# Down projection: a fourth group of seven products in the first chunk pair, activation sums made mid-group, chunk 0 added into the output buffer

**Trace summary.** One profiled execution on the slowest core, in us unless ns is written; L12 is line 12 of the kernel. 1 busy time (PEld: TensorE's weight loads), 2 busy tenths in 40 slices (PEclk: granted clock), 3 DMA queues, 4 the chain that ended last, 5 costly groups with the idle time before them and its releaser, 6 DMA issues.

```text
span 1625.0 us, 22106 instructions
## 1 busy us (share of the span) xinstructions
PE 1612.2 (99%) x7184; PEld 1330.5 (82%) x7184; DVE 1155.4 (71%) x1532; ACT 887.3 (55%) x1116; POOL 179.3 (11%) x373
## 2 busy tenths in 40 slices
PE   9999999999999999999999999999999999999997
PEld 7888888888888888888888888888888888888886
DVE  5687787876566576665665757676766777899886
ACT  6755555554444444444445655666566565555553
POOL 2633255252000000000000000000000000000000
PEclk9999999999999999999999999999999999999998
DMA  8967566677666766676666577777777777656563
GB/s 280 298 219 245 178 194 200 209 229 217 202 195 193 243 214 196 205 232 209 225 218 210 153 223 203 221 218 217 216 217 219 220 207 223 212 200 236 192 208 139
DMA packets 203692, 346.76 MB, mean 213 GB/s; under 512 B 28952, under 2 KB 45161, under 8 KB 203113
## 3 DMA queue, kind: packets, MB, share of 16 engines
q1 hardware_dynamic: 190281, 335.65, 65.5%
q0 software_dynamic: 10240, 9.46, 2.0%
q10 hardware_dynamic: 3104, 0.80, 0.2%
HBM read 318.02 MB, written 2.10 MB: 197 GB/s over the span
## 4 chain that ended last, share of the span: by engine, by line
PE 97%; DVE 1%; DMA 1%; POOL 0%; issue 0%; ACT 0%; SPq 0%; DVEq 0%; ACTq 0%; POOLq 0%
PE PS L2016 16%; PE PS L2018 16%; PE PS L2017 16%; PE PS L2079 6%; PE PS L2081 6%; PE PS L2080 6%; PE PS L2352 3%; PE PS L2351 3%; PE PS L2350 3%; PE PS L2235 3%; PE PS L2237 3%; PE PS L2236 3%; PE PS L2337 1%; PE PS L2336 1%; PE PS L2335 1%; PE PS L2091 1%
## 5 line engine op out<-in xcount | busy, mean ns | idle before, releaser
L1280 DVE TENSOR_TENSOR w_lo<-raw,w_hi 128x1024 fp32r<-128x1024 f32 x336 | 408.8, 1223 | 295.9 <-ACT w_hi L782 294.8
L782 ACT ACTIVATE w_hi<-raw 128x1024 fp32r<-128x1024 f32 x336 | 353.8, 1058 | 312.5 <-PE PS L2018 258.3
L2016 PE MATMUL PS<-w_hi,hT_hi 128*128 128x512 f32 x1056 | 411.8, 390 | 0.0
L2018 PE MATMUL PS<-w_hi,hT_lo 128*128 128x512 f32 x1056 | 410.9, 389 | 0.0
L2017 PE MATMUL PS<-w_lo,hT_hi 128*128 128x512 f32 x1056 | 410.8, 389 | 0.0
L2016 PEld LDWEIGHTS PS<-w_hi,hT_hi 128*128 128x128 f32 x1056 | 198.2, 188 | 43.5 <-issue 2.7
L2018 PEld LDWEIGHTS PS<-w_hi,hT_lo 128*128 128x128 f32 x1056 | 198.2, 188 | 41.4
L2017 PEld LDWEIGHTS PS<-w_lo,hT_hi 128*128 128x128 f32 x1056 | 198.2, 188 | 40.9
L1391 DVE TENSOR_TENSOR w_lo<-raw,w_hi 128x1024 fp32r<-128x1024 f32 x129 | 156.0, 1219 | 75.7 <-ACT w_hi L864 75.4
L864 ACT ACTIVATE w_hi<-raw 128x1024 fp32r<-128x1024 f32 x129 | 135.8, 1059 | 102.6 <-PE PS L2081 68.6
L2079 PE MATMUL PS<-w_hi,hT_hi 128*128 128x512 f32 x336 | 132.1, 393 | 0.2 <-DVE w_lo L1391 0.2
(11 more groups left out here) (283 smaller groups left out, 2419.3 us busy)
## 6 DMA issues: line engine op xcount, KB each, us to landing
raw<-in_w_up_dram SPq DMA_DIRECT2D x176, 512.0 KB, 4.0
raw<-in_w_in_dram SPq DMA_DIRECT2D x98, 512.0 KB, 4.1
raw<-in_w_gate_dram SPq DMA_DIRECT2D x96, 512.0 KB, 4.6
raw<-in_w_down_dram SPq DMA_DIRECT2D x88, 512.0 KB, 4.4
raw<-in_w_mem_kv_dram SPq DMA_DIRECT2D x32, 512.0 KB, 5.6
raw<-in_w_o_dram SPq DMA_DIRECT2D x32, 512.0 KB, 4.1
up_moved<-up_stage SPq DMA_DIRECT2D x352, 32.0 KB, 2.8
raw<-in_w_conv_out_dram SPq DMA_DIRECT2D x16, 512.0 KB, 3.8
```

What stands on the lines that cost most here:

```text
L782: nc.scalar.activation(w_hi[i % RING][:], raw[i % RING][:], ACT.Copy).then_inc(hi_ready, inc)
L1280: nc.vector.tensor_tensor(w_lo[i % RING][:], raw[i % RING][:], w_hi[i % RING][:].bitcast(F32), ALU.subtract).then_inc(lo_ready, inc)
L2016: nc.tensor.matmul(o, a_hi, b_hi, start=first, stop=False)
L2018: last = nc.tensor.matmul(o, a_lo, b_hi, start=False, stop=last_k)
```

**Starting point.**

- time, median of 3 runs: 1626.21 us (1626.05 to 1626.75)
- time of the profiled execution: 1626.76 us
- its span: 1625.0 us
- TensorE matmul busy: 1612.2 us (99%)
- VectorE busy: 1155.4 us (71%)
- ScalarE busy: 887.3 us (55%)
- chain that ended last: PE 97%, DVE 1%, DMA 1%

**Computes.**

```python
h = rmsnorm(x, g_ffn_pre[l])
u = causal_dwconv(h @ w_up[l], ffn_conv_w[l])
gate, val = jnp.split(u, 2, axis=-1)
x = x + rmsnorm((jax.nn.silu(gate) * val) @ w_down[l], g_ffn_post[l])
```

**Change tried.** The first pair gets four groups where it had three. `BETWEEN` is gone: its blocks, and others, become inner blocks of the groups or the group itself; `PRE[0]` has ten blocks where it had twelve, `POST[0]` two where it had four. The activation sums of groups 1 to 3 are made in `PRE[0]` and inside groups 1 and 2 (before: in `BETWEEN` and in `PRE[1]`). `add(0)` writes to the output buffer and not to the accumulator bank, chunk 0 is squared and scaled from there, and TensorE waits for `added` and not for `down_y` before `PRE[1]`.

```diff
@@ -23,7 +23,7 @@
 SQ = 32
 WARM = 6
 PLAIN = 1
-QUADS = (3, 4)
+QUADS = (4, 4)
 def build_block_kernel(nc, x, mem, g_mix_pre, w_in, w_gate, b_gate, conv_w, w_conv_out,
@@ -381,13 +381,13 @@
         def value_block(j, b):
             return value_conv[:, bass.ds(BPC * j + b, 1), :].rearrange("p a t -> p (a t)")
-        PRE = ([(0, i) for i in range(6, 18)], [(2, i) for i in range(8, 12)])
-        INNER = (([(1, i) for i in range(6, 10)], [(0, 20), (0, 21), (1, 10), (1, 11)], [(1, i) for i in range(14, 18)]),
+        PRE = ([(0, i) for i in range(8, 18)], [(2, i) for i in range(8, 12)])
+        INNER = (([(1, i) for i in range(8, 12)], [(0, 18), (0, 19), (1, 12), (1, 13)], [(0, 20), (0, 21), (1, 14), (1, 15)],
+                  [(1, i) for i in range(16, 20)]),
                  ([(3, i) for i in range(8, 12)], [(2, i) for i in range(12, 16)], [(3, i) for i in range(12, 16)],
                   [(2, 16), (2, 17), (3, 16), (3, 17)]))
-        BETWEEN = (([(0, 18), (0, 19)], [(1, 12), (1, 13)], []), ([], [], [], []))
-        POST = ([(1, i) for i in range(18, 22)], [(2, i) for i in range(18, 22)] + [(3, i) for i in range(18, 22)])
-        FIRST = {(0, 6), (1, 6), (2, 8), (3, 8)}
+        POST = ([(1, 20), (1, 21)], [(2, i) for i in range(18, 22)] + [(3, i) for i in range(18, 22)])
+        FIRST = {(0, 8), (1, 8), (2, 8), (3, 8)}
         unit, at_group = {}, {}
         loads, freed = [], {}
         u = dve_at = 0
@@ -409,11 +409,6 @@
                 for b, du in ((s1, 1), (s4, 4), (s7, 7), (s9, 9)):
                     unit[b] = u + du
                 u, dve_at = u + G_UNITS, dve_at + 15
-                for b in BETWEEN[p][f]:
-                    unit[b] = u
-                    loads.append(b)
-                    freed[b] = (dve_at, 0, u + 1)
-                    u, dve_at = u + 1, dve_at + 1
             for b in POST[p]:
                 unit[b] = u
                 loads.append(b)
@@ -648,7 +643,7 @@
                     move_squares(NUP - 1, 0, k)
                 elif 5 <= k < 5 + P // SQ:
                     move_squares(NUP - 1, 1, k - 5)
-                if k == 34:
+                if k == 30:
                     sp.wait_ge(block_done, N_DN)
                     sp.dma_start(g_last[:], g_ffn_post[0, :].partition_broadcast(P)).then_inc(glast_in, 16)
@@ -1189,7 +1184,7 @@
                 act.wait_ge(added, (1, 2, 4)[c])
                 for t in range(NT):
                     act.wait_ge(down_sq, AHEAD + NT * c + t)
-                    nc.scalar.activation(y_chunk(c, t), C_bank(c, t), ACT.Square,
+                    nc.scalar.activation((Q5, Q7)[t] if c == 0 else y_chunk(c, t), y_chunk(c, t) if c == 0 else C_bank(c, t), ACT.Square,
                                          accum_out=sq_part2[:, t, c:c + 1]).then_inc(down_sq, 1)
             def down_hi(n, src):
@@ -1220,16 +1215,16 @@
                 if p == 1 and f == 0:
                     down_squares(1)
                 down_split(s1)
-                if p == 0 and f == 0:
-                    value_done(NUP - 1, 7)
-                elif p == 0:
-                    left_hi(f)
                 summed_hi(n + 2, k + 1, B_sum)
                 summed_hi(n + 3, k + 2, w_sum[(n + 3 - N_DN) % RING])
                 down_split(s4)
                 summed_hi(n + 5, k + 3, B_sum)
                 down_split((2 * p + 1, 2 * f + 1), n + 6)
                 down_split(s7)
+                if p == 0 and f == 0:
+                    value_done(NUP - 1, 7)
+                elif p == 0 and f < 3:
+                    left_hi(f + 1)
                 down_split((2 * p, 2 * f + 1), n + 8)
                 down_split(s9)
                 if f == QUADS[p] - 1:
@@ -1240,21 +1235,19 @@
             for i, b in enumerate(PRE[0]):
                 down_split(b)
                 gate_done(NUP - 1, i)
-                value_done(NUP - 1, i - 5 if i - 5 < 7 else -1)
+                value_done(NUP - 1, i - 4)
                 if i == 4:
                     left_hi(0)
+                if i == 8:
+                    left_hi(1)
             for f in range(QUADS[0]):
                 seven(0, f)
-                for b in BETWEEN[0][f]:
-                    down_split(b)
             for b in POST[0]:
                 down_split(b)
             for i, b in enumerate(PRE[1]):
                 down_split(b)
                 if i == 0:
                     down_squares(0)
-                if i == 1:
-                    left_hi(3)
             for f in range(QUADS[1]):
                 seven(1, f)
             for b in POST[1]:
@@ -1850,7 +1843,7 @@
             def down_out(c):
                 dve.wait_ge(down_sq, AHEAD + NT * (c + 1))
                 for t in range(NT):
-                    last = nc.vector.tensor_tensor(y_chunk(c, t), C_bank(c, t), g_last[:, c * CW:(c + 1) * CW], ALU.mult)
+                    last = nc.vector.tensor_tensor(y_chunk(c, t), C_bank(c, t) if c else y_chunk(c, t), g_last[:, c * CW:(c + 1) * CW], ALU.mult)
                 last.then_inc(down_y, 1)
             def left_sums(f):
@@ -1905,7 +1898,7 @@
                 dve.wait_ge(folds, 4 * (c // 2) + 4)
                 dve.wait_ge(block_done, done)
                 for t in range(NT):
-                    last = nc.vector.tensor_tensor(C_bank(c, t), C_bank(c, t), y_chunk(c, t), ALU.add)
+                    last = nc.vector.tensor_tensor(C_bank(c, t) if c else y_chunk(c, t), C_bank(c, t), y_chunk(c, t), ALU.add)
                 last.then_inc(added, 1)
             def seven(p, f):
@@ -1924,8 +1917,8 @@
                 if p == 1 and f == 0:
                     down_out(1)
                 down_split(s1)
-                if p == 0 and f:
-                    left_lo(f)
+                if p == 0 and f == 0:
+                    left_lo(1)
                 landed((2 * p + 1, 2 * f + 1))
                 dve.wait_ge(block_done, n + 3 - RING + 1)
                 difference(T3, b22, b12)
@@ -1936,7 +1929,9 @@
                 down_split(s4)
                 down_lo(n + 5, B_sum)
                 if p == 0 and f == 0:
-                    value_done(NUP - 1, 7)
+                    value_done(NUP - 1, 6)
+                elif p == 0 and f < 3:
+                    left_sums(f + 1)
                 down_lo(n + 6, b22)
                 down_split(s7)
                 landed((2 * p, 2 * f + 1))
@@ -1944,35 +1939,34 @@
                 difference(B_sum, b21, B_sum)
                 down_lo(n + 8, b21)
                 down_split(s9)
+                if p == 0 and f == 0:
+                    value_done(NUP - 1, 7)
+                elif p == 0 and f < 3:
+                    left_lo(f + 1)
                 down_lo(n + 10, B_sum)
             for i, b in enumerate(PRE[0]):
                 down_split(b)
                 gate_done(NUP - 1, i)
-                value_done(NUP - 1, i - 5 if i - 5 < 7 else -1)
+                value_done(NUP - 1, i - 4)
                 if i == 3:
                     left_sums(0)
-                if i == 6:
+                if i == 5:
                     left_lo(0)
+                if i == 7:
+                    left_sums(1)
             for f in range(QUADS[0]):
                 seven(0, f)
-                for i, b in enumerate(BETWEEN[0][f]):
-                    down_split(b)
-                    if i == 0:
-                        left_sums(f + 1)
             fold(0)
             for b in POST[0]:
                 down_split(b)
-            add(0, last_group(0) + G_UNITS)
-            dve.wait_ge(glast_in, 16)
             for i, b in enumerate(PRE[1]):
                 down_split(b)
                 if i == 0:
-                    left_sums(3)
-                if i == 1:
+                    add(0, last_group(0) + G_UNITS)
+                if i == 2:
+                    dve.wait_ge(glast_in, 16)
                     down_out(0)
-                if i == 2:
-                    left_lo(3)
                 if i == 3:
                     add(1, N_DN + unit[POST[0][-1]] + 1)
             for f in range(QUADS[1]):
@@ -2388,15 +2382,11 @@
                 down_multiply(b)
             for f in range(QUADS[0]):
                 seven(0, f)
-                for b in BETWEEN[0][f]:
-                    pe.wait_ge(act_lo_done, AHEAD + b[1] // 2 + 1)
-                    down_multiply(b)
             for b in POST[0]:
                 down_multiply(b)
-            pe.wait_ge(down_y, 1)
+            pe.wait_ge(added, 1)
             for b in PRE[1]:
                 down_multiply(b)
-            pe.wait_ge(s_ready, 4)
             for f in range(QUADS[1]):
                 seven(1, f)
             for b in POST[1][:RING]:
```

**Effect.** About level: a run takes 0.25% more time than it did.

The changed kernel takes 1630.55 us (median of 12 runs, 1629.58 to 1632.71); the kernel before, timed beside it, 1626.62 us (12 runs, 1625.90 to 1626.92). The ratio is 1.0025, 95% interval 1.0017 to 1.0032: 3.9 us slower. The profiled execution was the quickest of the twelve, 1629.58 us with a span of 1627.8 us, 2.8 us above the span of before.

The account below looks back on a forecast made before the run. The prediction took TensorE to bound the stage, fully busy at full clock. It summed -1.36 us saved and about 2.5 us of waits to +1.1 us, forecasting 1627.3 us, range 1624.8 to 1630.2 us.

Parts of the forecast that it names:

- the size of the waits: In the first pair of the down projection, TensorE waits for feeding engines: about 2.5 us in all, set against 1.36 us saved.
- the first group: Groups begin two blocks (5.4 us) sooner; TensorE waits 2 to 3 us for VectorE up to the second weight difference.
- some tenths later: After the first group, VectorE's roughly 21 us per group against TensorE's 20.4 us adds waits of some tenths of a us.
- the mechanism: VectorE, already busy 19.57 of 20 us, gets eleven operations for four plus a set of sums, so TensorE waits for it.
- the saving: On TensorE, four plain blocks (48 matmuls) become one group of seven products (42): 1.36 us, 0.08% of the time.
- the addition of chunk 0: TensorE's wait for this addition costs nothing, since the last group, without sums, lets VectorE recover.
- The reason given for the first group: From the transposition's end at 1402 us, VectorE has about 18 us of work to the second difference, wanted near 1417.5 us.
- The prediction's own way to a slower time: VectorE and weight loads never regain their lead in groups 1 and 2; some 6 us of waits, 1630.8 us.

**Why the prediction was wrong.**

The change made the kernel 3.9 us slower (1626.62 to 1630.55 us) because TensorE, which never waited in the down projection before, now waits there for the low parts of the split weights, which VectorE writes. The main cause is the place in which VectorE makes the activation sums of groups 1 to 3: with these three sets left out, and all else of the change kept, the kernel took 1626.23 us, 4.3 us less. With the set of group 1 alone left out, which is now made ahead of the first group, it took 1627.92 us: 2.6 us go with that set and 1.7 us with the two that are now made inside groups 1 and 2. The six matmuls were saved (7178 in the trace against 7184), and their 1.36 us were lost in the waits.

The step that failed is the size of the waits in the prediction's sum. It put them at about 2.5 us, 2 to 3 us at the first group and "some tenths later". They came to 5.3 us (3.9 measured and 1.36 saved). Counted as late starts of matmuls, which without waits follow each other every 0.227 us, they were 2.8 us up to the first group's second weight difference, 1.4 us in groups 1 and 2 (the second and third group, as they count from 0), and the remaining 1.1 us are in no trace.

**What was right: the mechanism, the saving, the first group.** The prediction said that a fourth group saves six matmuls, 1.36 us, and that VectorE would be too late for the first group, which now starts two blocks sooner, by 2 to 3 us. In the trace of the changed kernel the late starts up to there are 2.8 us, and the product that uses the second difference, awaited for near 1417.5 us, starts at 1419.97 us. It also said that the addition of chunk 0 would cost nothing: put on the kernel before by itself, that part took 1626.53 us against 1626.61, and in the changed kernel no matmul starts late by more than 0.02 us behind group 2.

**The term that was mis-sized: "some tenths later".** The prediction held VectorE's work for a group with sums (21 us) against TensorE's 20.4 us and put the deficit of groups 1 and 2 at some tenths; 0.6 us in each of two groups would have been 1.2 us by its own figures. The trace shows 0.5 us of waits in group 1 and 0.9 us in group 2. With the sums of group 1 left out they were 1.37 us still, so they are not carried on from the start. In group 1 it is not the sum over the group that decides. A set of sums is 2.73 us in one piece (1442.31 to 1445.04 us in the changed kernel) and stands in front of the low part that the group's fifth product needs. Here is that low part (the first of the two) and the product that uses it in the second group of the kernel before, where VectorE was as far ahead as the ring of four let it be, and then the product in group 1 of the changed kernel:

```profile
1450.45 2.35 DVE L1878 TENSOR_TENSOR w_lo<-raw,w_hi 128x1024 fp32r<-128x1024 f32 x2
1454.12 0.39 PE L2335 MATMUL PS<-w_hi,S_hi 128*128 128x512 f32 x1
...
1446.31 0.50 PE L2329 MATMUL PS<-w_hi,S_hi 128*128 128x512 f32 x1 [0.17 <-DVE w_lo L1871]
```

Before, the low part was done at 1451.67 us and wanted at 1454.12: a lead of 2.45 us. A piece of 2.73 us does not fit into that, by 0.28 us. In the changed kernel the low part was done at about 1446.2 us, and TensorE, free at 1445.98, started at 1446.31 us, 0.33 us late. In group 2 the total counts as well. VectorE stood idle for over 0.2 us only once between 1435 and 1488 us, and the lead of the low part of its second weight difference, 0.41 us in group 1 (done at 1440.13 us, wanted at 1440.54), was gone, as these rows of the changed kernel show (done at 1460.25 + 1.22 = 1461.47 us, TensorE free at 1461.42):

```profile
1455.58 1.23 DVE L1871 TENSOR_TENSOR w_lo<-raw,w_hi 128x1024 fp32r<-128x1024 f32 x1 [0.24 <-ACT w_hi L1193]
...
1460.25 1.22 DVE L1871 TENSOR_TENSOR w_lo<-w_sum,w_hi 128x1024 fp32r<-128x1024 f32 x1
...
1461.52 0.50 PE L2329 MATMUL PS<-w_hi,S_hi 128*128 128x512 f32 x1
```

Where the slack went can be read off the durations. A plain block takes TensorE 12 x 0.227 = 2.72 us and VectorE one operation of 1.14 us; a product with a weight difference takes TensorE 1.36 us and VectorE two operations, 2.27 us. Before, a group with the pair of plain blocks behind it was 25.8 us of TensorE against 15 + 2 operations and one set of sums with its low part, 17 x 1.135 + 2.73 + 1.135 = 23.2 us, and the sums stood beside the pair. Without the pair it is 20.4 against 20.9 us. The Trainium skill, page "VectorE: DVE Perf Modes", section on the TRN2 errata, gives an fp32 addition of two tensors (N + 151) / 0.96 ns, by which 1024 elements take an estimated 1224 ns; the traces agree (1218 to 1225 ns for one). The operations that need not wait follow each other every 1.14 us in the traces.

**What was not foreseen at all: 1.1 us that the profiled execution does not have.** The saving and the late starts of the profiled execution add up to 1629.5 us; that execution was the quickest of twelve (1629.58 us), the median is 1630.55 us, and the runs spread over 3.1 us, before over 1.0 us. With each weight transfer halved the median was 1629.17 us, 0.2 us above its profiled execution, and the spread 1.2 us. With full transfers and the sums of group 1 left out, the median was 0.3 us above the profiled execution (1627.92 against 1627.62 us). So this part comes where full transfers, four groups and all the sums meet. That a VectorE without lead then passes a late landing on to TensorE is the likely reading, but no trace shows it, and which transfer it would be stays open. Transfers were no cause by themselves: without the sums of groups 1 to 3 they were full, and the median was 1626.23 us.

**The reason given for the first group was half right.** The prediction counted about 18 us of VectorE's work from the end of the transposition (the step of the last up projection that VectorE still has to do) to the second weight difference. Moving one set of sums ahead of the transposition, into the 1.3 us in which VectorE waited for its transfer, gained nothing (1630.62 us): VectorE then waited 1.62 us for ScalarE, which has to wait for the same transposition and make a convolution tap of 1.71 us before it splits the next block. The late transposition binds through both engines; without the sums of groups 1 to 3 there were still 0.89 us of late starts.

**The range and the chances.** The prediction gave 1624.8 to 1630.2 us, a chance of 0.85 for a change within 0.2% and of 0.14 for a kernel slower by more. The range's upper end stood for 1630.2 - 1626.21 + 1.36 = 5.35 us of waits; they were 5.29 us, counted from the 1626.62 us that the kernel before took beside the changed one. So waits that were told as the far end of what may happen came about. The prediction's own way to a slower time, 1630.8 us by some 6 us of waits because VectorE and the weight loads never win their lead back in groups 1 and 2, came close in its time but not in its place: VectorE did not win its lead back, but the waits in these two groups were 1.4 us, and with each weight load halved the kernel still took 1629.17 us. With VectorE at 19.57 of 20 us in the kernel before, and the blocks taken away in which it caught up, a slower kernel deserved far more than 0.14.

**What to carry to other kernels.**

Before a plain piece of work is turned into a cheaper one, see what the feeding engines did in its time: four plain blocks cost TensorE 1.36 us more than a fourth group does, but such blocks, between the groups, were where VectorE made the sums. Judge a stage whose engines are nearly even not by its totals alone but also by the longest piece of work that stands ahead of the next need, against the lead that the buffers can hold. When a lead is gone, also look at where long transfers stand in the queue and at waits that an engine working in order hands on to another.

**What the runs showed of the hardware.**

A single 1024 KB transfer in the weight queue was felt by the 512 KB loads issued behind it. In the changed kernel the two next ones took 7.3 and 7.5 us to land, and with three groups packed in the same way the next one took 8.7 us, where the median is 4.4 us; the long one itself took 7.0 and 8.2 us. The load issued just before it took 4.5 us in the changed kernel and 6.0 us with three groups, so whether the long one also slows what is ahead of it stays open. The Trainium skill, page "DMA: Bandwidth & Descriptors", section on queues, rings and completion order, says that descriptors of one queue are consumed in ring order on each engine; the loads behind agree with it.

Late starts of 0.1 to 0.9 us did not touch the clock: the granted clock was 1.00 in every stretch with waits.
